# The cache copies of a decoder step: sixty DMA issues moved from ScalarE's queue into SyncE's load queue

## The chip, the cores and the metric

The kernel runs on one core of one Trainium2 chip. The metric is the device time of one execution in microseconds, the median of several; smaller is better. Engines: PE is TensorE, ACT ScalarE, DVE VectorE, POOL GpSimd, SP SyncE, which here only issues DMAs. SP and ACT each have a DMA queue of their own; both queues feed the same 16 DMA engines of the core.

## What is computed

One step of a Hymba-style decoder layer, in float32, on 512 prompt tokens and on 8 sample sequences of 8 new tokens, each with a cache of 2048 past keys and values:

```python
proj = jnp.einsum('btd,de->bte', x, w_in)                 # 1024 -> 4096
q, k, v, g_att, gb, gc, hh, g_conv = jnp.split(proj, ...)
o_att = _dilated_attention(q, k_all, v_all, offset)       # windows (128,1), (512,4), (2048,16)
att = o_att * jax.nn.silu(g_att)
u = gc * hh                                               # causal conv of width 3 over u
z = gb * y_conv * jax.nn.silu(g_conv)
out = jnp.einsum('bte,ed->btd', jnp.concatenate([att, z], -1), w_out)
y = _layer_norm(DEEPNORM_ALPHA * x + out, ln_g, ln_b)
new_k = k_all[:, n_all - keep:]                           # the cache, shifted by 8, is an output
new_v = v_all[:, n_all - keep:]
```

The last two lines matter here: the new caches are outputs, so all of the old cache but eight positions has to be moved from one place in device memory to another, although only part of it is used in the attention.

## The kernel before, in words

Products are made in three passes of split operands: each float32 operand is cast to a high part (ACT) and a remainder (DVE), and PE multiplies high x high, low x high, high x low. The input projection has 32 tiles of 128 output columns. Each tile of weights (`w_raw`, two slots of 128 x 1024 words, 0.524 MB) is loaded by `load_w` (L234 to L239), cast to `w_hi` by ACT (`split_hi`, L418 to L426) and split into `w_lo` by DVE (`split_lo`, L715 to L719). A slot is loaded again once `w_lo` of its tile is done, so `load_w(t)` waits for tile t - 2.

The work goes in four rounds, one for each pair of heads: tiles 0 to 2 come first, then eight tiles a round for three rounds (from tile 3, 11 and 19), then five in the last. Between its projections PE does the prompt's attention, the sample's scores on the loaded keys (`k_buf`, four pieces of 1.311 MB for a round, `load_k`), and the sample's sums over the loaded values (`v_buf`, ten pieces of 0.524 MB, `load_v`). Round i + 1's keys are loaded in the second half of round i, a round's values in its first half. `save_v` and `save_k` store new keys and values, 256, 32 and 288 KB a round, together 0.59 MB. In the last round SP also loads `w_out` in eight slabs of 0.524 MB (`load_wo`, L325), which ACT (`split_wo`, L570) and DVE (`split_wo_lo`, L849) split. Then comes the output projection over five tiles of tokens, in the order 0, 1, 2, sample, 3, each followed on DVE by the residual add (L1021, reading `x_res`), the statistics, and the normalisation (to L1043), and by a store of `y` from SP.

SP's program is one list of loads and stores in a fixed order (L255 to L380); each entry waits for the semaphores of its own buffer, and the entries behind it wait with it. ACT's program is also a fixed list (`act_round` L588, `act_last_round` L636, and the loop of square roots behind it). In it `copy_next` (L463) issues the next of sixty copies from device memory to device memory, with no SBUF in between: 24 of the unused part of the cache (`copy_rest`, 1.049 MB each), 16 of the used keys (`copy_k`, 1.311 MB) and 20 of the used values (`copy_v`, 1.049 MB). They depend on nothing, and nothing waits for them but the end of the program (L380). ACT issues four ahead of the rounds, eleven in each of three rounds, thirteen in the last round up to the last cast of a gate's input, seven beside the casts of the output projection's operand, and three in the loop of square roots. The issue stands in ACT's own instruction stream, so an issue that finds the DMA queue full holds up the ACT work behind it.

```python
            def load_w(tile):
                slot = tile % 2
                if tile >= 2:
                    sp.wait_ge(w_lo_done, tile - 1)
                sp.dma_start(w_raw[:, slot * 1024:(slot + 1) * 1024],
                             d["w_tiles"][tile * P:(tile + 1) * P, :]).then_inc(w_in[slot], 16)
```

Of the kernel before, what the change touches and what calls it, by code (L numbers as in the profile page):

```python
# [7 lines left out]
P = 128  # L8
# [20 lines left out]
NPAIR = DEC_BATCH // 2  # L29
# [43 lines left out]
def layer_step(nc, d):  # L73

    with ExitStack() as ctx:
# [157 lines left out]
        def _(sp):  # L233
# [30 lines left out]
            sp.dma_start(mask_s[:, :], d["mask_s"]).then_inc(small_in, 16)  # L264

            def save_v(i):
# [16 lines left out]
            load_w(4)  # L283
            load_k(0, 1)
            save_v(0)
            load_w(5)
            load_k(0, 2)
            load_k(0, 3)
            save_k(0)
            for i in range(NPAIR - 1):  # L290


                t0 = tile0(i)
                load_w(t0 + 3)
                for n in range(0, 3):
                    load_v(i, n)
                load_w(t0 + 4)
                for n in range(3, 6):
                    load_v(i, n)
                load_w(t0 + 5)  # L300
                for n in range(6, 8):
                    load_v(i, n)
                load_w(t0 + 6)
                for n in range(8, 10):
                    load_v(i, n)
                load_w(t0 + 7)
# [12 lines left out]
            load_w(W_TILES - 1)  # L319
            for n in range(2, 4):  # L320
                load_v(NPAIR - 1, n)


# [93 lines left out]
        def _(act):  # L417
# [21 lines left out]

            def short_runs(rows):  # L440

                if rows.shape[1] == K_SLOT:
                    rows = rows.rearrange("r (m n) -> (r m) n", m=2)
                return rows.rearrange("(r a) n -> a r n", a=16)

            def copy_rest(n):
                name = ("k_rest", "v_rest")[n % 2]
                rows = slice(n // 2 * 256, (n // 2 + 1) * 256)
                act.dma_start(short_runs(d[name + "_out"][rows, :]), short_runs(d[name][rows, :])).then_inc(copied, 16)

            def copy_k(i, c):
                rows = slice((K_PIECES * i + c) * P, (K_PIECES * i + c + 1) * P)
                act.dma_start(short_runs(d["k_used_out"][rows, :]), short_runs(d["k_used"][rows, :]))\
                    .then_inc(copied, 16)

            def copy_v(i, s):
                rows = slice((V_PIECES * i + 2 * s) * P, (V_PIECES * i + 2 * s + 2) * P)
                act.dma_start(short_runs(d["v_used_out"][rows, :]), short_runs(d["v_used"][rows, :]))\
                    .then_inc(copied, 16)

            copies = iter(range(2 * REST_ROWS + NPAIR * (K_PIECES + V_PIECES // 2)))

            def copy_next():  # L463

                n = next(copies)
                if n < 2 * REST_ROWS:
                    copy_rest(n)
                elif n < 2 * REST_ROWS + NPAIR * K_PIECES:
                    n -= 2 * REST_ROWS
                    copy_k(n // K_PIECES, n % K_PIECES)  # L470
                else:
                    n -= 2 * REST_ROWS + NPAIR * K_PIECES
                    copy_v(n // (V_PIECES // 2), n % (V_PIECES // 2))

            def stage_v(i):
# [28 lines left out]
            split_x(4)  # L504
            copy_next()
            copy_next()
            copy_q(0)
            split_hi(2)
            copy_next()
            rows_v(0)  # L510
            split_hi(3)
            copy_next()
            copy_kk(0)
# [74 lines left out]
            def act_round(i):  # L588
                t0 = tile0(i)
                copy_c(i, 0)  # L590
                copy_next()
                if i:
# [3 lines left out]
                split_hi(t0 + 2)  # L596
                copy_next()
# [4 lines left out]
                copy_next()  # L602
                exp_prompt(i, 2)
                split_hi(t0 + 4)
                copy_next()
                exp_gate(t0 + G_CONV, 0)
                move_prompt(i, 2)
                copy_next()
                exp_prompt(i, 3)
# [4 lines left out]
                move_prompt(i, 3)  # L614
                copy_next()
                split_hi(t0 + 6)
                copy_next()
                out_prompt(i)
                exp_gate(gate_tile(i), 0)
                rows_v(i + 1)  # L620
                copy_next()
                move_sample(i, 0)
# [4 lines left out]
                copy_q(i + 1)  # L627
                copy_next()
                split_hi(t0 + 8)
                copy_next()  # L630
                copy_kk(i + 1)
                copy_next()
                split_hi(t0 + 9)
                out_sample(i)

            def act_last_round(i):  # L636
                t0 = tile0(i)
                copy_c(i, 0)
                copy_next()
# [4 lines left out]
                copy_next()  # L644
                move_prompt(i, 0)
# [3 lines left out]
                split_hi(t0 + 3)  # L649
                copy_next()  # L650
                move_prompt(i, 2)
# [3 lines left out]
                split_hi(t0 + 4)  # L655
                copy_next()
                out_prompt(i)
                move_sample(i, 0)
                move_sample(i, 1)
                copy_next()  # L660
# [4 lines left out]
                copy_next()  # L665
                split_wo(2)
                split_wo(3)
                exp_gate(t0 + G_CONV, 1)
                copy_next()
                split_wo(4)  # L670
                split_wo(5)
                copy_next()
                exp_gate(gate_tile(i), 0)
                copy_next()
                split_wo(6)
                split_wo(7)
                copy_next()
# [4 lines left out]
                copy_next()  # L682
                copy_next()
                copy_next()
                for t in TOKEN_TILES[1:]:
                    if t == QT:
                        out_sample_turned(i)
                        split_sample()
                        copy_next()
                    else:  # L690
                        split_mix(1 + t)
                        copy_next()
                        copy_next()

# [4 lines left out]
            for t in range(QT + 1):  # L699
# [7 lines left out]
                nc.scalar.activation(std[0:rows, :], rstd[0:rows, :], ACT.Sqrt).then_inc(ln_sqrt, 1)  # L707
                if t < 3:
                    copy_next()

# [779 lines left out]
```

## Time and profile before

| | us |
|---|---|
| median of 3 runs (374.04 to 376.03) | 374.33 |
| the profiled execution's own time | 374.94 |
| its span in the trace | 373.1 |
| PE busy | 357.4 |
| DVE busy | 200.4 |
| ACT busy | 117.9 |
| DMA moved | 141.06 MB, mean 378 GB/s |

The span runs from the first to the last instruction of the trace; the execution's time holds some 1.8 us more. Busy time says how long an engine worked, not whether the end waited for it: for that one reads what ended each engine's idle time. "SPq" and "ACTq" rows are the issues of DMAs on those engines; the time of such a row is the time that the issue took, not the transfer. The DMA figure of a window is what the 16 engines moved in it. The rows that the prediction rests on stand two sections below.

### The profile page before, as it was taken

What the parts mean: (1) busy time and instruction counts of PE and PEld (TensorE: products, weight loads), DVE (VectorE), ACT (ScalarE), POOL (GpSimd) and SP (SyncE); (2) the same over time, 40 slices, a digit from 0 to 9 for tenths busy, and PEclk for the clock granted to TensorE, in tenths of its full rate; (3) what the DMA queues carried; (4) which work ended last, traced back from release to release, by engine and by line L of the source; (5) the groups of instructions that cost most, each with busy time, mean ns of one, the idle gap of its engine ahead of it and who ended that gap; (6) DMA issues with size and microseconds to landing.
All of it is one profiled execution on the core that took longest, in us unless ns stands there. A gap on an engine that the chain in (4) does not pass through costs nothing.

```text
span 373.1 us, 7697 instructions
## 1 busy us (share of the span) xinstructions
PE 357.4 (96%) x3268; PEld 313.3 (84%) x3268; DVE 200.4 (54%) x376; ACT 117.9 (32%) x236; POOL 11.8 (3%) x28
## 2 busy tenths in 40 slices
PE   7999999999999999999999999999999997999991
PEld 5999888899989888999898889998769985888780
DVE  3534446855134658551346585514447898185755
ACT  4433323442233324422332244222444643130100
POOL 0000000000100000001000000010000003000000
PEclk9999999999999999999999999999999998999997
DMA  7999999999999994999999979999999999999993
GB/s 276 408 422 418 419 417 417 384 380 412 399 403 420 374 320 184 383 408 408 392 413 409 387 285 375 419 422 406 416 416 416 416 409 338 368 316 382 382 374 130
DMA packets 34548, 141.06 MB, mean 378 GB/s; under 512 B 3409, under 2 KB 3793, under 8 KB 32465
## 3 DMA queue, kind: packets, MB, share of 16 engines
q1 hardware_dynamic: 18194, 73.46, 49.6%
q10 hardware_dynamic: 16320, 67.11, 47.0%
q8 instruction: 26, 0.43, 0.4%
q14 instruction: 8, 0.07, 0.0%
HBM read 135.80 MB, written 71.86 MB: 557 GB/s over the span
## 4 chain that ended last, share of the span: by engine, by line
PE 88%; DMA 6%; DVE 3%; ACT 1%; issue 1%; SPq 0%; ACTq 0%; DVEq 0%
PE pj_b L1052 10%; PE pj_a L1052 10%; PE pj_b L1054 9%; PE pj_b L1053 9%; PE pj_a L1053 8%; PE pj_a L1054 8%; PE sc L1176 5%; PE sc L1212 5%; DMA wo_raw<-in_w_out 4%; PE px L1370 3%; PE px L1371 3%; PE px L1372 3%; PE po L1155 3%; PE px L1125 3%; PE pt L1142 2%; DMA k_buf<-in_xT 2%
## 5 line engine op out<-in xcount | busy, mean ns | idle before, releaser
L1052 PE MATMUL pj_a<-x_hi,w_hi 128*128 128x288 f32 x256 | 78.8, 308 | 1.8 <-DVE x_lo L725 1.8
L1052 PE MATMUL pj_b<-x_hi,w_hi 128*128 128x288 f32 x256 | 78.6, 307 | 0.7 <-DVE mix L829 0.7
L1053 PE MATMUL pj_a<-x_lo,w_hi 128*128 128x288 f32 x256 | 75.6, 295 | 0.0
L1053 PE MATMUL pj_b<-x_lo,w_hi 128*128 128x288 f32 x256 | 75.5, 295 | 0.0
L1054 PE MATMUL pj_b<-x_hi,w_lo 128*128 128x288 f32 x256 | 75.3, 294 | 0.0
L1054 PE MATMUL pj_a<-x_hi,w_lo 128*128 128x288 f32 x256 | 75.3, 294 | 0.0
L1052 PEld LDWEIGHTS pj_a<-x_hi,w_hi 128*128 128x128 f32 x256 | 48.0, 187 | 10.8 <-issue 7.7
L718 DVE TENSOR_TENSOR w_lo<-w_raw,w_hi 128x1024 fp32r<-128x1024 f32 x32 | 39.1, 1223 | 25.2 <-ACT w_hi L426 25.2
L1052 PEld LDWEIGHTS pj_b<-x_hi,w_hi 128*128 128x128 f32 x256 | 48.0, 187 | 5.0 <-issue 2.4
L426 ACT CAST w_hi<-w_raw 128x1024 fp32r<-128x1024 f32 x32 | 33.5, 1046 | 57.3 <-PE pj_b L1054 44.8
L1054 PEld LDWEIGHTS pj_b<-x_hi,w_lo 128*128 128x128 f32 x256 | 48.2, 188 | 0.0
L1054 PEld LDWEIGHTS pj_a<-x_hi,w_lo 128*128 128x128 f32 x256 | 48.1, 188 | 0.0
L1053 PEld LDWEIGHTS pj_a<-x_lo,w_hi 128*128 128x128 f32 x256 | 48.1, 188 | 0.0
L1053 PEld LDWEIGHTS pj_b<-x_lo,w_hi 128*128 128x128 f32 x256 | 48.1, 188 | 0.0
L813 DVE RECIPROCAL rg<-rg 128x288 f32<-128x288 f32 x16 | 31.3, 1953 | 0.6
L778 DVE CUSTOM_DVE_ANT_0 p_pr<-px,mask_pr 128x512 f32<-128x512 f32 (+3 forms) x32 | 14.4, 487 | 20.5 <-PE px L1125 20.5
L520 ACT ACTIVATE p_pr<-p_pr,stat 128x512 f32<-128x512 f32 (+3 forms) x32 | 17.7, 555 | 22.1 <-DVE stat L778 22.1
L1370 PE MATMUL px<-wo,x_hi 128*128 128x512 f32 x48 | 19.6, 408 | 2.5 <-issue 2.5
L1212 PE MATMUL sc<-v_buf,pt_s 128*32 128x128 f32 x640 | 21.4, 275 | 0.0
L1176 PE MATMUL sc<-k_buf,q_bd 128*32 128x320 f32 x256 | 20.5, 439 | 0.0
L526 ACT COPY pt_pr<-pt 128x512 f32<-128x512 f32 (+3 forms) x32 | 12.0, 430 | 24.8 <-PE pt L1142 24.8
L1371 PE MATMUL px<-wo,x_hi 128*128 128x512 f32 x48 | 19.7, 410 | 0.0
(131 smaller groups left out, 421.5 us busy)
## 6 DMA issues: line engine op xcount, KB each, us to landing
k_buf<-in_k_used SPq DMA_DIRECT2D x16, 1280.0 KB, 13.2
v_buf<-in_v_used SPq DMA_DIRECT2D x40, 512.0 KB, 15.0
out_k_used_out<-in_k_used ACTq DMA_DIRECT2D x16, 1280.0 KB, 13.0
out_v_used_out<-in_v_used ACTq DMA_DIRECT2D x20, 1024.0 KB, 19.6
w_raw<-in_w_tiles SPq DMA_DIRECT2D x32, 512.0 KB, 9.6
out_k_rest_out<-in_k_rest ACTq DMA_DIRECT2D x12, 1024.0 KB, 11.9
out_v_rest_out<-in_v_rest ACTq DMA_DIRECT2D x12, 1024.0 KB, 12.1
wo_raw<-in_w_out SPq DMA_DIRECT2D x8, 512.0 KB, 16.9
```

The lines of the kernel that those rows point to most:

```text
L426: nc.scalar.copy(w_hi[:, c], w_raw[:, c]).then_inc(w_hi_done, 1)
L520: nc.scalar.activation(p, p, ACT.Exp, bias=negmax_pr[:, e:e + 1], scale=-1.0, accum_out=sum_pr[:, e:e + 1]).then_inc(pr_exp, 1)
L718: nc.vector.tensor_tensor(w_lo[:, c], w_raw[:, c], w_hi[:, c].bitcast(F32), ALU.subtract)\
L778: nc.vector.tensor_tensor_reduce(out=p_pr[:, e * SEQ:e * SEQ + w], in0=px[e][:, 0:w], in1=mask_pr[:, SEQ - w:], scale=-SCALE, scalar=BIG, ...
L813: nc.vector.reciprocal(rg[:, c], rg[:, c]).then_inc(g_step, 1)
L1052: nc.tensor.matmul(out, w_hi[:, w], x_hi[:, c], start=(k == 0), stop=False)
L1053: nc.tensor.matmul(out, w_hi[:, w], x_lo[:, c], start=False, stop=False)
L1054: return nc.tensor.matmul(out, w_lo[:, w], x_hi[:, c], start=False, stop=(k == KT - 1))
L1176: last = nc.tensor.matmul(sc[r * 32:r * 32 + 32, 0:K_COLS], q, k_buf[:, k0:k0 + K_COLS], start=(b == 0), stop=(b == 1 and not ends), skip_ ...
L1212: last = nc.tensor.matmul(sc[r * 32:r * 32 + 32, b * P:(b + 1) * P], pt_s[:, t * P + r * 32:t * P + r * 32 + 32], v_buf[:, v0:v0 + P], sta ...
L1370: nc.tensor.matmul(out, x_hi[:, tok], wo[:, hi], start=(n == 0), stop=False)
L1371: nc.tensor.matmul(out, x_hi[:, tok], wo[:, lo], start=False, stop=False)
```

## The change

All sixty copies are issued by SP, in its program order, instead of by ACT. The functions `short_runs`, `copy_rest`, `copy_k`, `copy_v`, `copy_next` and the iterator `copies` move from ACT's block to SP's with `act.dma_start` turned into `sp.dma_start`; the order of the copies, their shapes and their semaphore stay. Every `copy_next()` in ACT's program goes. In SP's program four stand ahead of the rounds, twelve in each of three rounds, six in the last round, and fourteen in the loop over the output's tiles.

```diff
             load_k(0, 1)
+            copy_next()
             save_v(0)
             load_w(5)
             load_k(0, 2)
+            copy_next()
             load_k(0, 3)
+            copy_next()
+            copy_next()
             save_k(0)
             for i in range(NPAIR - 1):
...
                 for n in range(0, 3):
                     load_v(i, n)
+                copy_next()
                 load_w(t0 + 4)
                 for n in range(3, 6):
                     load_v(i, n)
+                copy_next()
                 load_w(t0 + 5)
                 for n in range(6, 8):
                     load_v(i, n)
+                copy_next()
+                copy_next()
                 load_w(t0 + 6)
                 for n in range(8, 10):
                     load_v(i, n)
+                copy_next()
+                copy_next()
                 load_w(t0 + 7)
                 load_k(i + 1, 0)
+                copy_next()
                 load_w(t0 + 8)
                 load_k(i + 1, 1)
+                copy_next()
                 load_w(t0 + 9)
                 load_k(i + 1, 2)
+                copy_next()
+                copy_next()
                 save_v(i + 1)
                 load_w(t0 + 10)
                 load_k(i + 1, 3)
+                copy_next()
+                copy_next()
                 save_k(i + 1)
             load_w(W_TILES - 2)
             for n in range(0, 2):
                 load_v(NPAIR - 1, n)
+            copy_next()
             load_w(W_TILES - 1)
             for n in range(2, 4):
                 load_v(NPAIR - 1, n)
+            copy_next()
...
             load_wo(1)
             load_v(NPAIR - 1, 6)
             load_v(NPAIR - 1, 7)
+            copy_next()
             sp.wait_ge(k_used, pieces + 3)
             load_wo(2)
             load_v(NPAIR - 1, 8)
             load_v(NPAIR - 1, 9)
+            copy_next()
             sp.wait_ge(k_used, pieces + 4)
             load_wo(3)
             load_wo(4)
+            copy_next()
             sp.wait_ge(k_saved, 16 * NPAIR)
             sp.wait_ge(v_saved, 16 * NPAIR)
             sp.wait_ge(pr_pv, QT * NPAIR)
             load_wo(5)
             load_wo(6)
+            copy_next()
             sp.wait_ge(s_masked, K_PIECES * NPAIR)
             load_wo(7)
...
                 sp.dma_start(x_res[0:rows, t % 2 * 1024:(t % 2 + 1) * 1024],
                              d["x_rows"][y_rows(t), :]).then_inc(res_in[t % 2], 16)
+                for _ in range((0, 4, 4, 4, 2)[t]):
+                    copy_next()
                 if t >= 1:
                     sp.wait_ge(ln_done, t)
```

## Rows read from the trace of the kernel before

**Rows 1.** The page: busy us (share of the span) x instructions.

```profile
PE 357.4 (96%) x3268; PEld 313.3 (84%) x3268; DVE 200.4 (54%) x376; ACT 117.9 (32%) x236; POOL 11.8 (3%) x28
```

**Rows 2.** Windows: us, PE, PEld, DVE, ACT, POOL busy, clock, DMA share, GB/s.

```profile
104.02:178.56 74.54, 74.54 (x761) 66.78 (x759) 37.59 (x77) 23.93 (x52) 2.27 (x5) 1.00 0.93 362
178.56:253.11 74.55, 74.55 (x761) 66.80 (x760) 37.60 (x77) 23.93 (x52) 2.28 (x5) 1.00 0.99 387
253.11:300.00 46.89, 45.35 (x465) 39.36 (x464) 26.23 (x61) 20.57 (x45) 0.38 (x2) 1.00 1.02 415
310.00:315.00 5.00, 4.15 (x11) 3.31 (x12) 4.90 (x8) 1.05 (x1) 0.96 (x1) 0.66 1.04 338
323.60:335.00 11.40, 11.40 (x51) 9.20 (x50) 7.15 (x12) 3.57 (x6) 0.00 (x0) 1.00 0.99 318
335.00:365.00 30.00, 30.00 (x130) 23.06 (x128) 18.70 (x31) 1.77 (x5) 0.00 (x0) 1.00 1.01 377
```

**Rows 3.** Waits of PE from 255 to 312 us: total, times, longest.

```profile
PE px L1370 <- issue: 2.5, 1, 2.5
```

**Rows 4.** Timeline of ACT and DVE at the split of `w_out`: start, us, what, idle before.

```profile
296.79 1.05 ACT L572 CAST wo<-wo_raw 128x1024 fp32r<-128x1024 f32 x1 [3.07 <-DMA wo_raw<-in_w_out]
296.79 0.58 ACTq L458 DMA_DIRECT2D out_v_used_out<-in_v_used  x1
...
307.29 1.05 ACT L572 CAST wo<-wo_raw 128x1024 fp32r<-128x1024 f32 x1 [1.70 <-DMA wo_raw<-in_w_out]
...
297.87 1.23 DVE L852 TENSOR_TENSOR wo<-wo_raw,wo 128x1024 fp32r<-128x1024 f32 x1 [0.51 <-ACT wo L572]
```

**Rows 5.** Timeline of PE, ACT and DVE in the output projection.

```profile
323.67 0.39 PE L1229 MATMUL pt<-ident,y_pad 128*128 128x128 f32 x2
...
325.36 0.44 ACT L568 COPY att_s<-pt 64x64 f32<-64x64 f32 x2 [4.98 <-issue]
...
326.29 1.36 ACTq L458 DMA_DIRECT2D out_v_used_out<-in_v_used  x1
...
330.00 1.28 DVE L1021 SCALAR_TENSOR_TENSOR y_t<-x_res,px 128x512 f32<-128x512 f32 x2
...
363.70 0.69 DVE L1021 SCALAR_TENSOR_TENSOR y_t<-x_res,px 128x512 f32<-128x512 f32 x1 [4.14 <-DMA x_res<-in_x_rows]
365.16 0.69 DVE L1021 SCALAR_TENSOR_TENSOR y_t<-x_res,px 128x512 f32<-128x512 f32 x1 [0.78 <-PE px L1372]
```

**Rows 6.** Timeline of SP's issues, and PE's start of tile 7.

```profile
21.34 0.33 SPq L238 DMA_DIRECT2D w_raw<-in_w_tiles  x1
...
40.32 0.33 SPq L238 DMA_DIRECT2D w_raw<-in_w_tiles  x1
...
68.41 0.40 PE L1052 MATMUL pj_a<-x_hi,w_hi 128*128 128x288 f32 x1
...
147.60 0.33 SPq L238 DMA_DIRECT2D w_raw<-in_w_tiles  x1
...
163.04 0.33 SPq L238 DMA_DIRECT2D w_raw<-in_w_tiles  x1
...
309.22 1.53 SPq L368 DMA_DIRECT2D x_res<-in_x_rows  x2
...
335.53 0.34 SPq L373 DMA_DIRECT2D out_y<-y_t  x1
...
352.21 0.59 SPq L368 DMA_DIRECT2D x_res<-in_x_rows  x1
...
370.09 0.34 SPq L376 DMA_DIRECT2D out_y<-y_t  x1
```

**Rows 7.** What SP waited for: us in total, times, longest.

```profile
SPq L238 <- DVE w_lo L718: 186.8, 29, 11.2
```

**Rows 8.** The page: DMA issues, KB each, median us to landing.

```profile
k_buf<-in_k_used SPq DMA_DIRECT2D x16, 1280.0 KB, 13.2
```

**Rows 9.** Tile `x_res`, the two loads issued between 309 and 311 us.

```profile
DMA to landing us min/median/max: 10.4/11.6/12.8
```

More of the change, by code:

```diff
@@ L264, in _, with short_runs, copy_rest, copy_k @@
             sp.dma_start(mask_s[:, :], d["mask_s"]).then_inc(small_in, 16)
+            def short_runs(rows):
+                if rows.shape[1] == K_SLOT:
+                    rows = rows.rearrange("r (m n) -> (r m) n", m=2)
+                return rows.rearrange("(r a) n -> a r n", a=16)
+            def copy_rest(n):
+                name = ("k_rest", "v_rest")[n % 2]
+                rows = slice(n // 2 * 256, (n // 2 + 1) * 256)
+                sp.dma_start(short_runs(d[name + "_out"][rows, :]), short_runs(d[name][rows, :])).then_inc(copied, 16)
+            def copy_k(i, c):
+                rows = slice((K_PIECES * i + c) * P, (K_PIECES * i + c + 1) * P)
+                sp.dma_start(short_runs(d["k_used_out"][rows, :]), short_runs(d["k_used"][rows, :]))\
+                    .then_inc(copied, 16)
+            def copy_v(i, s):
+                rows = slice((V_PIECES * i + 2 * s) * P, (V_PIECES * i + 2 * s + 2) * P)
+                sp.dma_start(short_runs(d["v_used_out"][rows, :]), short_runs(d["v_used"][rows, :]))\
+                    .then_inc(copied, 16)
+            copies = iter(range(2 * REST_ROWS + NPAIR * (K_PIECES + V_PIECES // 2)))
+            def copy_next():
+                n = next(copies)
+                if n < 2 * REST_ROWS:
+                    copy_rest(n)
+                elif n < 2 * REST_ROWS + NPAIR * K_PIECES:
+                    n -= 2 * REST_ROWS
+                    copy_k(n // K_PIECES, n % K_PIECES)
+                else:
+                    n -= 2 * REST_ROWS + NPAIR * K_PIECES
+                    copy_v(n // (V_PIECES // 2), n % (V_PIECES // 2))
             def save_v(i):
@@ L438, in _ @@
             split_hi(1)
[L440 to L473, printed above, removed]
             def stage_v(i):
@@ L504, in _ @@
             split_x(4)
-            copy_next()
-            copy_next()
             copy_q(0)
             split_hi(2)
-            copy_next()
             rows_v(0)
             split_hi(3)
-            copy_next()
             copy_kk(0)
@@ L590, in act_round @@
                 copy_c(i, 0)
-                copy_next()
                 if i:
@@ L596, in act_round @@
                 split_hi(t0 + 2)
-                copy_next()
                 move_prompt(i, 0)
@@ L601, in act_round @@
                 move_prompt(i, 1)
-                copy_next()
                 exp_prompt(i, 2)
                 split_hi(t0 + 4)
-                copy_next()
                 exp_gate(t0 + G_CONV, 0)
                 move_prompt(i, 2)
-                copy_next()
                 exp_prompt(i, 3)
@@ L614, in act_round @@
                 move_prompt(i, 3)
-                copy_next()
                 split_hi(t0 + 6)
-                copy_next()
                 out_prompt(i)
@@ L620, in act_round @@
                 rows_v(i + 1)
-                copy_next()
                 move_sample(i, 0)
@@ L627, in act_round @@
                 copy_q(i + 1)
-                copy_next()
                 split_hi(t0 + 8)
-                copy_next()
                 copy_kk(i + 1)
-                copy_next()
                 split_hi(t0 + 9)
@@ L638, in act_last_round @@
                 copy_c(i, 0)
-                copy_next()
                 out_sample_turned(i - 1)
@@ L643, in act_last_round @@
                 split_hi(t0 + 2)
-                copy_next()
                 move_prompt(i, 0)
@@ L649, in act_last_round @@
                 split_hi(t0 + 3)
-                copy_next()
                 move_prompt(i, 2)
@@ L655, in act_last_round @@
                 split_hi(t0 + 4)
-                copy_next()
                 out_prompt(i)
@@ L659, in act_last_round @@
                 move_sample(i, 1)
-                copy_next()
                 split_wo(0)
@@ L664, in act_last_round @@
                 move_sample(i, 2)
-                copy_next()
                 split_wo(2)
@@ L668, in act_last_round @@
                 exp_gate(t0 + G_CONV, 1)
-                copy_next()
                 split_wo(4)
                 split_wo(5)
-                copy_next()
                 exp_gate(gate_tile(i), 0)
-                copy_next()
                 split_wo(6)
                 split_wo(7)
-                copy_next()
                 exp_gate(gate_tile(i), 1)
@@ L681, in act_last_round @@
                 out_sample(i)
-                copy_next()
-                copy_next()
-                copy_next()
                 for t in TOKEN_TILES[1:]:
@@ L688, in act_last_round @@
                         split_sample()
-                        copy_next()
                     else:
                         split_mix(1 + t)
-                        copy_next()
-                        copy_next()
             for i in range(NPAIR - 1):
@@ L707, in _ @@
                 nc.scalar.activation(std[0:rows, :], rstd[0:rows, :], ACT.Sqrt).then_inc(ln_sqrt, 1)
-                if t < 3:
-                    copy_next()
         @block.vector
```

## The prediction

> **What bounds the kernel now.** I read the page first: PE is busy for 357.4 of 373.1 us [rows 1]. It idles mainly ahead of the first products and behind the last one, so a change that touches only DMA issues can win little and can lose much. Then the windows: in the second and third round PE is busy for the whole stretch, at full clock, while the DMA engines are busy for 0.93 and 0.99 of it and move 362 and 387 GB/s; in the last round they move 415 GB/s at a share of 1.02 [rows 2]. So the 16 DMA engines are the second, nearly full resource, and the question is which transfer comes late when their order changes.
>
> Next, the waits of PE from 255 us on: the longest is 2.5 us ahead of the first output product [rows 3]. The timeline says what stands behind it: ACT casts the `w_out` slabs as they land, the fourth at 296.79 us after waiting 3.07 us for its DMA and the last at 307.29 us after 1.70 us, and DVE, which makes the low parts, runs on almost without a pause from 297.87 us, where it had idled 0.51 us [rows 4]. Four us after the last landing PE starts the output. **The landing of `wo_raw` is the one place ahead of the output where DMA sets the end.** The second is the tail: the last tile's first residual add starts at 363.70 us, 4.14 us after DVE was ready, when `x_res` lands; its second half starts at 365.16 us, when PE is done [rows 5]. The difference, less one add of 0.69 us, is 0.77 us of slack for that load.
>
> My sum is made against the profiled run, 374.94 us (span 373.1 and 1.84 outside it). The median of the three runs is 374.33, 0.61 lower; I carry the sum over to the median. About 0.5% (1.9 us) is what a measurement of this kernel can tell from no change.
>
> **What is removed from ACT.** Sixty issues at 0.58 us [rows 4], 35 us of its queue. Up to 309 us that gives nothing: PE has no idle time in the rounds, and the waits of rows 3 and 4 are for DMA. In the output ACT's issues do block it: `att_s` stood 4.98 us behind copies and ran at 325.36 us [rows 5]. PE's transpose before it ends at about 324.1 us [rows 5], so `att_s` moves up 1.2 us; the cast of the last token tile no longer stands behind an issue of 1.36 us [rows 5], another 0.8 us by the same chain. DVE's first add, now at 330.00 us, and the first `y` store, now at 335.53 us [rows 5, 6], come **2.0 us earlier**. That moves nothing by itself, since PE is busy through to 365 us; it only starts the tail's transfers earlier.
>
> **What is added to SP.** The same sixty issues, 35 us. SP waits 186.8 us for `w_lo` alone [rows 7], so they lie beside waiting, but every one stands ahead of later loads, and each load now lands behind every copy issued before it. Four covers, checked one by one:
> - *k and v loads* are issued half a round and more ahead of their matmuls; a few us are covered.
> - *Stores of k and v* gate only the next round's writes to `qk` and `v_rows`, a round later.
> - *w tiles in the first round.* From the issue of tile 4 at 21.34 us to tile 7, issued at 40.32 us [rows 6], the queue gets 8.19 MB of loads and stores and five copies (5.24 MB). At 415 and 381 GB/s (below) that is 19.7 + 13.8 = 33.5 us: tile 7 lands at about 57.4 us, with 1.6 us to start and 1 us to land. PE starts that tile at 68.41 us [rows 6], so 11 us, less cast and subtraction (1.05 and 1.23 us), are left: nothing. (The 2.6 us are an estimate: the last y store, alone on the engines, was issued at 370.09 us [rows 6] and ended the span 3.0 us later, of which its 0.524 MB take 1.3; the other 1.7 us I raise somewhat for a busy queue.)
> - *w tiles later* have the same cover or more, as long as the queue doesn't fall behind from round to round.
>
> **The rate decides that.** A round holds 8 w, 10 v and 4 k loads and the stores: 4.19 + 5.24 + 5.24 + 0.59 = 15.27 MB (a k load is 1280 KB, 1.311 MB, [rows 8], and a k copy as much; a tile of 128 x 1024 words is 0.524 MB). The third round's twelve copies are all of k, 12 x 1.311 = 15.73 MB. Together 31.0 MB in 74.55 us is 416 GB/s, as much as the kernel ever moved: **that round has no reserve**. Before, a load and a copy were in flight together nearly always, from two queues. In one queue a copy has its neighbours in order. What a copy then costs no row shows. The nearest rows: with both queues busy the rate is 415 GB/s; from 323.6 to 335 us, when SP has nothing in flight (its last two loads, issued by 309.22 + 1.53 us, took 12.8 us at most), copies alone make 318 GB/s [rows 2, 6, 9]. Four copies in twelve stand singly between loads, eight in pairs. I take 415 for the single ones, and for the pairs the middle, 367, since each pair has loads at both ends: a third of the bytes at 415 and two thirds at 367 make **381 GB/s; bounds 318 and 415.** The Trainium skill, "DMA: Bandwidth & Descriptors", section "Issuing engines are not separate DMA queues", says that issuing from several engines "will only save the time on the sequencer it takes to initiate the DMA"; by that rule the rate stays 415, and the sum below would be 373.8 us instead of 376.6.
>
> **Sum up to `w_out`.** I count from 163.4 us: the two steps issued from 147.60 us on hold 2.88 MB each, 13.9 us at 415 with 1.6 us to start, so the queue has just drained when the step of 163.04 us comes [rows 6]. From there to the last `w_out` slab the program issues 30.02 MB of loads and stores and 27.26 MB of copies (24 to 45).
> - At 415 for all: 57.28 MB, 138.0 us, and 1 us of landing: 302.4 us, and a pause or two of the queue make it some 303.5. Ahead of 307.29 by 3.8 us. DVE can use only the 0.51 us that it idled [rows 4], as its own work then fills the time up to the output: **-0.5 us**.
> - At 381: 72.3 + 71.5 = 143.8 us, so 308.2 us, **0.9 us late**. The fourth slab stands 10.5 us ahead of the last (two copies, four slabs), so 297.7 against 296.79: also late by 0.9. DVE's chain has no reserve from there on, so PE starts the output **+0.9 us** later.
> - At 318: 72.3 + 85.7 = 158.0 us, so 322.4 us: **+15 us**, and the first two rounds add some 4 us.
>
> **Sum of the tail.** SP issues four copies by 312 us, then waits for `ln_done`; the engines empty them by about 325 us and idle until the first `y` store, at 335.53 - 2.0 + 0.9 = 334.4 us. Then it issues without a gap that matters: y0, x_res of tile 2, four copies, y1, the sample's x_res, four copies, y2, the last x_res: 2.88 MB and 8.39 MB, 11.27 MB in one queue. Before, the last x_res passed the copies in its own queue, and landed 11.5 us after its issue at 352.21 us [rows 5, 6]. Now it lands behind eight of them. The row nearest in mixture is this stage itself, 377 GB/s from 335 to 365 us [rows 2]: 29.9 us, so 334.4 + 1.6 + 29.9 + 1.0 = 366.9 us. The two adds (some 1.3 us) then end at 368.2 us instead of 365.16 + 0.69 = 365.85: **+2.3 us, in which the 0.9 us of PE is contained**, not added. Bounds: at 415 the load lands at 364.2 us, PE (at 366.1) decides, and +0.9 is left; with copies at 318, 8.39 MB take 26.4 us and the loads 6.9: 370.3 us, +5.8. The last two copies (2.1 MB, 5.6 us) and y3 are through by 373 us, before the last y store, which comes after the normalisation and is 2.3 us later too; they cost nothing unless copies are slow.
>
> **Sum:** 0 from ACT, +0.9 from `w_out`, taken up in the +2.3 from the tail: 377.2 us for the profiled run, **376.6 us** on the median.
>
> **Rivals.**
> - *No difference (0.33).* Copies in one queue keep 415 GB/s, and the tail does too. `w_out` gives 0.5 us, the x_res arrives with PE: 374.33 - 0.5 = **373.8 us**, up to 376.2 with a tail between. For it: two queues busy do move 415, and the engines need not be in step, so that one may load while another copies. Against it: the 318 GB/s of copies alone [rows 2]. The Trainium skill's rule on issuing engines ("DMA: Bandwidth & Descriptors", the section named above) would have it come out so.
> - *Slow copies all along (0.13).* At 318 GB/s the third round asks 36.8 + 49.5 = 86.3 us of 74.55. The queue fills, SP stands in an issue, w tiles come late, and PE waits every tile at the round's end. 15 to 19 us: **389 to 393 us**. Against it: singles and pairs stand between loads.
> - *Faster (0.11).* The one mechanism: `w_out` lands earlier, so that PE's gap of 2.5 us shrinks and the clock holds. The granted clock was 0.66 from 310 to 315 us [rows 2], right after that gap, so 1.7 us of the 5 were lost; the shorter gaps of the last round, 46.89 - 45.35 = 1.54 us in all up to 300 us, left it at 1.00 [rows 2]. With the 0.51 us that is 2.2 us, **372.1 us**. It decides only if a gap of 2.0 us no longer costs the clock and the tail runs at 415. Against it: DVE's own work keeps the gap near 2 us.
>
> **How the numbers follow.** Forecast, 0.43: slower by 2 to 6 us, likeliest 376.6. The range reaches from the faster case to well into the slow one, 372.8 to 386: below lies about half of the faster case, above about all of the slowest. Faster by over 0.5% (under 372.5): 0.11; within 0.5%: 0.33; slower (over 376.2): 0.56. Most of the chance is of one sign, but the likeliest value lies near the limit, so "same" keeps a third.
>
> **What would show it.** Right: all DMA on one queue; DMA engines with pauses between 322 and 334 us; first `y` store about a us earlier; the last x_res landing at 366 to 367 us and DVE waiting for it; the casts of `w_out` within 2 us of before; PE without waits in the rounds. Wrong: w casts waiting for their DMA in the third round (the slow rival), the last add still released by PE (no difference), or the window of 310 to 315 us at full clock (faster).

## The result, and the profile after

The change is **slower**: 382.39 us, median of six runs (380.59 to 384.61), against 374.28 us for the kernel before beside it; ratio 1.0206, interval 1.0169 to 1.0242. The profiled execution took 380.59 us, the lowest of the six (span 378.6): the sums below are made against it, 5.65 us over the profiled execution of before. The 1.8 us up to the median are in no trace of this run; a slower execution of the same kernel stands in experiment 5.

The page of the changed kernel says that one DMA queue (q1) now carries 140.57 MB, 95.3% of the time of the 16 engines; its line of busy times stands below. PE worked 1.1 us longer than before [rows 1] in a span that is 5.5 us longer: the loss is waiting.

```profile
PE 358.5 (95%) x3268; PEld 314.6 (83%) x3268; DVE 200.2 (53%) x376; ACT 117.2 (31%) x236; POOL 11.0 (3%) x28
```

Windows of the changed kernel (columns as in rows 2):

```profile
104.02:178.56 74.54, 74.54 (x760) 66.79 (x759) 37.59 (x77) 23.75 (x52) 2.28 (x5) 1.00 1.00 395
178.56:253.11 74.55, 74.55 (x760) 66.80 (x759) 37.58 (x77) 23.75 (x52) 2.28 (x5) 1.00 1.02 404
253.11:300.00 46.89, 45.35 (x464) 39.35 (x463) 24.11 (x58) 19.31 (x43) 0.38 (x2) 1.00 1.02 415
...
305.00:310.00 5.00, 5.00 (x22) 5.00 (x23) 4.90 (x6) 2.34 (x4) 0.00 (x0) 0.50 0.21 84
310.00:315.00 5.00, 5.00 (x92) 4.11 (x92) 4.97 (x7) 2.79 (x6) 0.00 (x0) 0.97 0.04 9
...
320.00:334.00 14.00, 14.00 (x63) 11.28 (x62) 7.65 (x13) 3.48 (x6) 0.00 (x0) 1.00 0.78 262
334.00:370.00 36.00, 31.83 (x137) 24.46 (x135) 17.62 (x30) 1.78 (x5) 0.00 (x0) 0.98 0.99 339
```

Read it from the top. The rounds carry twelve copies instead of eleven at 395 and 404 GB/s, and PE has no idle time in them. The first loss is around 300 us; from 305 to 315 the DMA engines, full there before (1.04 from 310 to 315 us [rows 2]), stand at 0.21 and 0.04. SP is then in a wait of 18.8 us for PE's last sums over the values (`sc`) before it loads `ln_gb`, and the copies of the tail stand behind that entry of its program; in the kernel before SP had the same wait, but ACT went on issuing copies. The second loss is behind 334 us.

The chain that ended last, from 280 us on (start, us, what), shows both places: a slab of `w_out` that took 17.21 us, and an `x_res` that took 17.42 us.

```profile
281.83 17.21 DMA wo_raw<-in_w_out
299.06 1.06 ACT wo L592
300.14 1.22 DVE wo L843
...
304.24 0.47 DVE mix L820
304.75 0.61 PE pj_b L1043
305.36 0.24 PE pj_b L1044
...
313.15 0.44 PE px L1361
...
352.54 17.42 DMA x_res<-in_x_rows
369.98 1.28 DVE y_t L1012 x2
```

The first place: the fourth slab is cast at 299.06 instead of 296.79 us [rows 4]. DVE works in program order, so the reciprocal of the gate and the mixing behind it are late too, and PE waits for the mixing. From 255 to 318 us, PE's longest wait is no longer the one of rows 3 but

```profile
PE pj_b L1043 <- DVE mix L820: 3.4, 1, 3.4
```

Right behind this gap the granted clock is 0.50 (1.2 GHz) from 305 to 310 us, and a matmul of the gate's product takes 0.24 us in the chain (from one start to the next; 0.13 us in the kernel before). In the kernel before, the same mixing ran 2.27 us earlier (timeline of DVE):

```profile
301.97 0.46 DVE L829 TENSOR_TENSOR mix<-pj_b,rg 128x288 f32<-128x288 f32 x1
```

There the gap and the low clock came one step later, ahead of and in the output projection [rows 2, 3]. So PE starts the output at 313.15 us instead of 310.85, **2.3 us late**, but then at full clock: without a gap, its 31.83 us from 334 us on end at 365.8, 0.7 us behind the kernel before (365.1). By themselves the late slabs would have cost 0.7 us in this run.

The second place is SP's timeline in the output (issues only), and DVE's last residual add:

```profile
313.98 0.90 SPq L425 DMA_DIRECT2D x_res<-in_x_rows  x2
314.92 2.61 SPq L284 DMA_DIRECT2D out_v_used_out<-in_v_used  x4
334.02 0.35 SPq L432 DMA_DIRECT2D out_y<-y_t  x1
334.41 0.43 SPq L425 DMA_DIRECT2D x_res<-in_x_rows  x1
334.89 2.96 SPq L284 DMA_DIRECT2D out_v_used_out<-in_v_used  x4
...
341.93 5.32 SPq L284 DMA_DIRECT2D out_v_used_out<-in_v_used  x4
352.14 0.35 SPq L432 DMA_DIRECT2D out_y<-y_t  x1
352.54 0.79 SPq L425 DMA_DIRECT2D x_res<-in_x_rows  x1
```

```profile
369.98 1.28 DVE L1012 SCALAR_TENSOR_TENSOR y_t<-x_res,px 128x512 f32<-128x512 f32 x2 [8.55 <-DMA x_res<-in_x_rows]
```

The last `x_res` is issued as early as before (352.54 against 352.21 us [rows 6]) but lands after 17.4 us instead of 11.5, behind eight copies of its own queue. DVE idles 8.55 us for it, PE is done 4 us before, and both halves of the last add start at 369.98 us: they end at 371.26 instead of 365.85, **5.4 us late**, which is the span's 5.5.

The Trainium skill, "DMA: Bandwidth & Descriptors", section "Queues, rings and completion order", says that each DMA engine takes the descriptors of a ring in the order of the ring; this tail agrees: with no copies ahead of it the same load takes 4.3 us (third experiment), with them 17.4.

### The profile page after: what moved, and what is told of

The parts are those of the page before. It is cut to its first block, busy times and chain, and to the rows that moved or that the text cites. A ratio compares the mean times of both kernels' runs of the same rounds, so it can differ in the third digit from the quotient of the medians.

```text
span 378.6 us, 7697 instructions
## 1 busy us (share of the span) xinstructions
PE 358.5 (95%) x3268; PEld 314.6 (83%) x3268; DVE 200.2 (53%) x376; ACT 117.2 (31%) x236; POOL 11.0 (3%) x28
## 3 DMA queue, kind: packets, MB, share of 16 engines
q1 hardware_dynamic: 34514, 140.57, 95.3%
## 4 chain that ended last, share of the span: by engine, by line
PE 78%; DMA 11%; SPq 5%; DVE 4%; ACT 1%; issue 0%; DVEq 0%
PE pj_b L1043 10%; PE pj_a L1043 9%; PE pj_b L1045 8%; PE pj_b L1044 8%; PE pj_a L1044 8%; PE pj_a L1045 8%; DMA x_res<-in_x_rows 5%; DMA wo_raw<-in_w_out 5%; PE sc L1203 5%; PE sc L1167 5%; PE px L1116 3%; PE po L1146 2%; PE px L1361 2%; PE px L1363 2%; PE px L1362 2%; SPq L253 2%
## 5 line engine op out<-in xcount | busy, mean ns | idle before, releaser
L1043 PE MATMUL pj_b<-x_hi,w_hi 128*128 128x288 f32 x256 | 79.8, 312 | 3.5 <-DVE mix L820 3.4
L1044 PE MATMUL pj_b<-x_lo,w_hi 128*128 128x288 f32 x256 | 76.6, 299 | 0.0
L1045 PE MATMUL pj_b<-x_hi,w_lo 128*128 128x288 f32 x256 | 76.3, 298 | 0.0
L1043 PEld LDWEIGHTS pj_b<-x_hi,w_hi 128*128 128x128 f32 x256 | 49.1, 192 | 7.9 <-DVE mix L820 3.7
L1044 PEld LDWEIGHTS pj_b<-x_lo,w_hi 128*128 128x128 f32 x256 | 49.2, 192 | 0.0
L1045 PEld LDWEIGHTS pj_b<-x_hi,w_lo 128*128 128x128 f32 x256 | 49.2, 192 | 0.0
L1361 PE MATMUL px<-wo,x_hi 128*128 128x512 f32 x48 | 19.1, 397 | 0.0
L1203 PEld LDWEIGHTS sc<-v_buf,pt_s 128*32 128x32 f32 x640 | 16.3, 109 | 3.3 <-issue 3.3
```

The lines of the kernel that those rows point to most:

```text
L1043: nc.tensor.matmul(out, w_hi[:, w], x_hi[:, c], start=(k == 0), stop=False)
L1044: nc.tensor.matmul(out, w_hi[:, w], x_lo[:, c], start=False, stop=False)
L1045: return nc.tensor.matmul(out, w_lo[:, w], x_hi[:, c], start=False, stop=(k == KT - 1))
L1203: last = nc.tensor.matmul(sc[r * 32:r * 32 + 32, b * P:(b + 1) * P], pt_s[:, t * P + r * 32:t * P + r * 32 + 32], v_buf[:, v0:v0 + P], sta ...
L1361: nc.tensor.matmul(out, x_hi[:, tok], wo[:, hi], start=(n == 0), stop=False)
```

## The experiments

Two theories. **Order**: the copies lose time only where a needed load stands behind them in the one queue, at two places, the slabs and the last `x_res`; placed elsewhere they cost nothing. **Rate**: one queue moves copies too slowly wherever they stand. The first four expectations take the two places of Order apart, as the "w_out theory" and the "tail theory". Ratios are to the kernel before, run on the same chip; beside experiments 1 to 4 it took 375.70 us.

**1 and 2. Each part alone.** In the first, ACT issues the last fourteen copies (`act_copy`; one of them a step later than before) and SP the first 46; in the second the reverse.

```diff
# tail on ACT
-                for _ in range((0, 4, 4, 4, 2)[t]):
-                    copy_next()
...
                 out_sample(i)
+                for n in range(46, 50):
+                    act_copy(n)
```

> The first 46 copies stay in SP's queue as in the change, the last 14 go back to ACT's queue, beside the output projection as before. Tail theory (the last x_res behind eight copies in one queue is what the change costs; the 2.3 us that PE starts the output later are given back by the clock): 373.5 to 376 us, the fourth w_out slab still lands at about 299 us and PE starts the output at about 313 us, but the last x_res lands at 364 to 365 us. w_out theory (the copies that stand ahead of the w_out slabs in the last round cost the time): at least 377 us, as the start of the output is as late as in the change. Rate theory (copies in one queue are slower wherever they stand): 377 to 380 us, as 46 of 60 copies are still in SP's queue.

> The other half: the first 46 copies from ACT at the places of the kernel before, the last 14 in SP's loop over the output's tiles as in the change. Tail theory: 379 to 384 us, w_out lands as before or a little sooner (the last slab at 305 to 308 us), the last x_res at 368 to 371 us. w_out theory: 374 to 376 us. Rate theory: 375 to 378 us, as 14 of 60 copies are in SP's queue.

Measured: 1.0049 (1.0016 to 1.0083) with the tail on ACT, 1.013 (1.0091 to 1.0168) with only the tail on SP. Both halves lose, and together nearly as much as the change; the tail is the larger. The first, 377.53 us, lies above the tail theory's range, though the kernel before was 1.4 us slower beside it too; its interval stands above 1, so the slabs have a part. The second, 380.98 us, lies where the tail theory had it and outside both others. The windows of the tail and DVE's timeline at the last `x_res`, with the tail on ACT and then on SP:

```profile
320.00:334.00 14.00, 14.00 (x63) 11.28 (x62) 7.22 (x11) 2.09 (x4) 0.00 (x0) 1.00 1.03 348
334.00:366.00 32.00, 32.00 (x139) 24.92 (x138) 18.86 (x32) 3.27 (x7) 0.00 (x0) 1.00 1.02 366
```

```profile
367.23 1.28 DVE L1038 SCALAR_TENSOR_TENSOR y_t<-x_res,px 128x512 f32<-128x512 f32 x2 [4.64 <-DMA x_res<-in_x_rows]
```

```profile
320.00:334.00 14.00, 14.00 (x63) 11.28 (x62) 7.91 (x13) 3.48 (x6) 0.00 (x0) 1.00 0.59 197
334.00:366.00 32.00, 31.58 (x136) 24.24 (x134) 17.34 (x29) 1.78 (x5) 0.00 (x0) 1.00 1.00 331
```

```profile
370.72 1.29 DVE L1021 SCALAR_TENSOR_TENSOR y_t<-x_res,px 128x512 f32<-128x512 f32 x2 [8.64 <-DMA x_res<-in_x_rows]
```

The same bytes: from SP the engines stand idle for 0.41 of the time ahead of the first `y` store, as the next copies stand in the program behind that store's wait for `ln_done`, and then they are slower. In the first kernel the slabs are late (the fourth is cast at 300.4 us) and PE waits 4.3 us for the mixing. Its last `x_res` lands at 367.2 us, not at 364 to 365, but 11.0 us after its issue, as before the change (11.5): it is issued late, not held behind copies. In the second the fourth slab is cast at 297.2, close to before.

**3. No copies in the tail.** The last fourteen copies are left out, so part of the new value cache is not written.

> The change without the last 14 copies: they are left out, so part of new_v_sample is not written. Tail theory: 373 to 375.5 us; the last x_res lands within 5 us of its issue, PE decides the last add (365 to 366 us). w_out theory: 377 us or more, as nothing up to the output is changed. Rate theory: 376 to 380 us.

Measured: 1.0035 (1.0012 to 1.0059). The last `x_res` lands at 357.0 us, 4.3 after its issue, and PE releases the last add again, at 366.04 us against 365.16 in [rows 5]. The median, 376.73 us, is again above the tail theory's range, by about what the kernel before was slower beside it. What is left over the kernel before, 0.35%, goes with the slabs: PE's wait for the mixing is still 3.8 us.

**4. The tail's copies in another order**, seven early.

```diff
-                for _ in range((0, 4, 4, 4, 2)[t]):
+                for _ in range((0, 7, 4, 0, 3)[t]):
```

> The change with the 14 copies of the tail set out as 7, 4, 0, 3 instead of 4, 4, 4, 2 over the tiles 1 to 4: three more fill the pause of the DMA engines ahead of the first y store, and none stands between the sample's x_res and the last x_res. All copies are in SP's queue. Tail theory: the last x_res stands behind four copies fewer of those issued after 340 us and lands at 359 to 362 us, so PE decides the last add: 374 to 377 us; the sample's x_res comes later (355 to 358 us), which costs nothing as DVE then waits for PE anyway. w_out theory and rate theory: 380 to 384 us, as in the change.

Measured: 1.0076 (1.0052 to 1.01): better than the change, but short of what was expected. The last `x_res` came at 362.9 us, 0.9 us past the expected range; the sample tile's, for which I had expected 355 to 358 us, came at 360.6, 18.1 us after its issue, and DVE's work on that tile then held the last adds until 367.48:

```profile
360.64 0.68 DVE L1012 SCALAR_TENSOR_TENSOR y_t<-x_res,pt 64x512 f32<-64x512 f32 x1 [7.88 <-DMA x_res<-in_x_rows]
```

So every load of the tail has its own due time. Here one queue moved 360 GB/s from 334 to 366 us, so 331 to 339 is no property of SP's queue as such.

**5. The change again**, beside the next three.

> The change itself once more, on the chip on which the next three kernels run, so that they can be set beside it. Both theories: ratio to the kernel before 1.017 to 1.024 (it was 1.0206), the last x_res lands 10 to 13 us after the last x_res of the kernel before, and the fourth w_out slab is cast at 298 to 300 us. A ratio under 1.012 would say that the chip, and not the order of the transfers, made much of the difference.

Measured: 1.0184 (1.0124 to 1.0243). In its trace the fourth slab is cast only at 301.4 us (expected 298 to 300), PE waits 5.2 us for the mixing, and the last `x_res` lands at 372.9 us, 9.2 us behind that of [rows 5] (expected 10 to 13): the same two places, each later than in the first trace of the change.

**6. Slabs first.** All copies stay on SP; the four between the slabs and two more go behind the last slab, where the engines stood idle, and the other twelve (the expectation says eight) stand 5, 3, 0, 4, so that few are ahead of the late loads.

```diff
             load_v(NPAIR - 1, 7)
-            copy_next()
...
             load_v(NPAIR - 1, 9)
-            copy_next()
...
             load_wo(4)
-            copy_next()
...
             load_wo(6)
-            copy_next()
             sp.wait_ge(s_masked, K_PIECES * NPAIR)
             load_wo(7)
+            for _ in range(6):
+                copy_next()
...
-                for _ in range((0, 4, 4, 4, 2)[t]):
+                for _ in range((0, 5, 3, 0, 4)[t]):
```

> All copies stay on the one queue. The four copies that stood between the w_out slabs and two more are issued behind the last slab, and the eight copies left over stand 5, 3, 0, 4 behind the second to fifth x_res, less the two that came forward. Order theory (what is late is late because copies stand ahead of it in its queue): the fourth slab is cast at about 293 us instead of 299, TensorE's wait for DVE's mixing (3.4 us) is gone, its output projection starts at about 310 us, the last x_res lands at 356 to 362, and the time is 373 to 376.5 us, ratio 0.995 to 1.004. Rate theory (one queue moves the copies too slowly, wherever they stand): the bytes are the same, so the time stays at 378 us or more, ratio over 1.01.

Measured: **0.9943** (0.9912 to 0.9973), under the lower end of what I expected and faster than the kernel before. The rate theory falls: one queue, the same bytes, 2.4% less time than the change beside it. PE's wait for the mixing is 0.4 us; the fourth slab was cast at 297.6 us, not at 293; the last `x_res` lands at 355.3, and PE releases the last add:

```profile
297.63 1.05 ACT L590 CAST wo<-wo_raw 128x1024 fp32r<-128x1024 f32 x1 [2.79 <-DMA wo_raw<-in_w_out]
...
364.43 0.69 DVE L1010 SCALAR_TENSOR_TENSOR y_t<-x_res,px 128x512 f32<-128x512 f32 x1 [4.81 <-PE px L1361]
```

**7. Copies alone, from two queues.**

```diff
-                for _ in range((0, 4, 4, 4, 2)[t]):
+                for _ in range((0, 7, 0, 0, 0)[t]):
...
                 out_sample(i)
+                for n in range(53, 60):
+                    act_copy(n)
```

> The last fourteen copies in one block ahead of the output's stores, seven from the load queue behind the second x_res and seven from ScalarE behind its last piece of the last round. It measures copies with nothing beside them, from two queues at once. If a single queue is what holds copies at 318 to 348 GB/s when they run alone, two together reach 390 GB/s or more between 320 and 332 us. If it is the copies themselves, the rate stays at 310 to 355 GB/s. Of the time: under 380 us by either.

The window in which copies run alone from both queues; then the same for SP's queue in experiment 4 and ACT's in experiment 1, after their last load has landed and ahead of the first store:

```profile
324.50:334.00 9.50, 9.50 (x43) 7.68 (x42) 7.79 (x13) 3.48 (x6) 0.00 (x0) 1.00 1.01 339
```

```profile
321.00:334.00 13.00, 13.00 (x58) 10.46 (x58) 7.00 (x12) 3.48 (x6) 0.00 (x0) 1.00 1.01 322
```

```profile
327.00:339.00 12.00, 12.00 (x54) 9.64 (x53) 7.29 (x13) 3.16 (x4) 0.00 (x0) 1.00 1.02 325
```

The engines are busy throughout, at 339 GB/s from both queues, 322 from SP alone and 325 from ACT alone (318 in [rows 2]). That is far from the 390 GB/s that I expected of two queues if the single queue were the limit: it is the copies, more than the number of queues. The timelines of SP and DVE in experiment 7:

```profile
315.85 17.31 SPq L284 DMA_DIRECT2D out_v_used_out<-in_v_used  x5
333.89 5.61 SPq L432 DMA_DIRECT2D out_y<-y_t  x1
...
366.85 1.29 DVE L1032 SCALAR_TENSOR_TENSOR y_t<-x_res,px 128x512 f32<-128x512 f32 x2 [26.06 <-DMA x_res<-in_x_rows]
```

The time missed what I wrote for either case: 391.97 us, one run. The third `x_res` needed 27 us, and PE waited 13.7 us for the accumulators that DVE could not empty. It is the order theory at its dearest; I had not counted that a full queue also holds SP's own issues.

**8. No two copies in a row** in the rounds: in each pair one copy moves ahead of a v or k load.

> In the rounds of the change no two copies stand next to each other in the queue any more (the four pairs of a round are pulled apart by one load each); the rest is as in the change. Pairs theory (two copies in a row run at about 370 GB/s, one between loads at about 415): the rate from 104 to 253 us rises from 400 to 410 GB/s or more, the fourth slab is cast at 294.5 to 297.5 instead of 299, TensorE's wait for the mixing shrinks to under 2 us, and the time is 378.5 to 381, ratio 1.011 to 1.017, since the last fourteen copies are untouched. Single-queue theory (the queue sets the rate, whatever the order): the rate stays within 3 GB/s of 400, the slab at 298.5 to 299.5, ratio 1.018 to 1.024.

Measured: 1.0136 (1.0074 to 1.0199), within reach of both theories. The rate of the third round is 409 GB/s against 403 in the change beside it, that of the second 392 in both; the fourth slab is cast at 298.3 us, 3.1 us earlier than in the change beside it but later than the pairs theory asks. Inconclusive: the intervals of the two times overlap.

**9 to 11. The two halves of the reordering**, each alone, and both again. The first leaves the four copies between the slabs where they are; the second moves them behind the last slab and leaves the tail at 4, 4, 4, 2.

```diff
# tail only
             load_wo(7)
+            for _ in range(2):
+                copy_next()
...
-                for _ in range((0, 4, 4, 4, 2)[t]):
+                for _ in range((0, 5, 3, 0, 4)[t]):
# slabs only
             load_wo(7)
+            for _ in range(4):
+                copy_next()
```

> One half of the reordering that made the change faster than the kernel before: the four copies between the w_out slabs stay where the change puts them, and only the fourteen behind the last slab are placed anew (two ahead of the output's loads, then 5, 3, 0, 4). Order theory: the fourth slab is still cast at 298 to 300 us with a wait for the mixing of 3 to 5 us, the last x_res lands by 363, the time is 0.3 to 0.8% over the kernel before (ratio 1.001 to 1.008), so that the tail's order alone was worth over 1%. Rate theory (the order is of no matter): ratio 1.015 or more.

> The other half: the four copies are issued behind the last w_out slab, and the fourteen of the tail stand as in the change (4, 4, 4, 2). Order theory: the fourth slab is cast at 293 to 295 us and DVE's mixing holds TensorE by under 1 us, but the last x_res still lands at 365 to 371 and sets the end: ratio 1.009 to 1.017. If the w_out slabs were the main loss, the ratio falls under 1.006. Rate theory: 1.015 or more.

> Both halves together once more, with more rounds, on one chip with the halves: it was 0.9943 [0.9912, 0.9973]. Order theory: the two halves add up, so that the time saved against the change is the sum of what each saves, and the ratio is 0.992 to 1.000. If the first measurement owed its half per cent to the chip it ran on, the ratio is 1.000 to 1.004.

Measured: 1.0015 (0.9978 to 1.0052) with the tail's order alone, 1.0099 (1.0069 to 1.013) with the slabs' alone, 0.9939 (0.9904 to 0.9974) with both. ACT's fourth cast and DVE's last add with the tail's order alone, then with the slabs' alone:

```profile
301.27 1.05 ACT L594 CAST wo<-wo_raw 128x1024 fp32r<-128x1024 f32 x1 [5.41 <-DMA wo_raw<-in_w_out]
...
368.26 0.69 DVE L1014 SCALAR_TENSOR_TENSOR y_t<-x_res,px 128x512 f32<-128x512 f32 x1 [4.80 <-PE px L1365]
```

```profile
294.61 1.05 ACT L590 CAST wo<-wo_raw 128x1024 fp32r<-128x1024 f32 x1 [1.50 <-DMA wo_raw<-in_w_out]
...
367.53 1.29 DVE L1010 SCALAR_TENSOR_TENSOR y_t<-x_res,px 128x512 f32<-128x512 f32 x2 [8.43 <-DMA x_res<-in_x_rows]
```

Each cure takes away its own wait and leaves the other: the releaser of the last add is PE in the first and the DMA in the second. Ten of the measurements make a table:

| ratio to before | tail as in the change | tail reordered, on ACT or left out |
|---|---|---|
| four copies between the slabs | 1.0206, 1.0184 | 1.0049, 1.0035, 1.0015 |
| none there, or on ACT | 1.013, 1.0099 | 0.9943, 0.9939, 0.9935 |

(Experiments 4, 7 and 8 stand outside it.) From 1.0195, the mean of the change's two, the tail's order saves 0.018 and the slabs' 0.0096; together 0.0276 if they add, measured 0.0256 (0.9939), the same within the intervals.

**12. Both, and the pairs of the rounds pulled apart** (the last 0.9935 of the table).

> Both halves, and the pairs of copies in the rounds pulled apart by one load each. Order theory: the rounds feed TensorE without a stall either way and the slabs already come in time, so the ratio is the same as with both halves alone, within 0.003. Pairs theory: 5 GB/s more in the rounds bring the slabs in 1 to 3 us earlier and take what is left of the waits ahead of the output projection, ratio lower by 0.002 to 0.006.

Measured: 0.9935 (0.9907 to 0.9964), the same as with both halves: the pairs do not matter for the time.

Where the better version wins against the kernel before, in one trace: in experiment 11 the fourth slab is cast at 294.28 instead of 296.79 us [rows 4], so DVE mixes 1.22 us earlier than before (301.97), the last `x_res` lands at 354.6 us, and PE alone releases the last add, again 1.21 us earlier than in [rows 5]. Its rows on DVE:

```profile
300.75 0.46 DVE L818 TENSOR_TENSOR mix<-pj_b,rg 128x288 f32<-128x288 f32 x1
...
363.95 0.69 DVE L1010 SCALAR_TENSOR_TENSOR y_t<-x_res,px 128x512 f32<-128x512 f32 x1 [4.81 <-PE px L1361]
```

The span is 1.2 us shorter, as these rows say (371.9 us); the medians differ by 1.6 us, and what makes the rest is not shown. Experiment 6 wins by another way: there the mixing runs 0.84 us later than before (302.81 us) and PE starts the output 0.85 us later (311.70), but the clock from 310 to 315 us is 1.00 instead of 0.66 [rows 2], and the last add comes 0.73 us earlier. So the reordering takes away what the change lost, in both traces; why it also gains 0.6% on the kernel before is shown only in part.

## Why the prediction came out as it did

The sign and the two places were right, and the median lies in the range, but the range was wide: the forecast in words, slower by 2 to 6 us, was exceeded (8.1 us in the medians), and the likeliest value was 5.8 us low. Of these, 3.4 us are in the profiled run (380.59 against 377.2); the others are that the median lies 1.8 us above that run, where I had carried it 0.6 below. Step by step:

- **ACT freed: 0 us.** Right. The first `y` store came at 334.02 us (predicted 334.4), 1.5 us earlier than before although PE had started the output 2.3 us later, and nothing ended earlier for it. That the two numbers agree so well is partly luck. The chain behind PE's transpose became 2.3 us shorter, near the 2.0 of the sum; but the transpose was only 0.7 us late (324.40 against 323.67 us [rows 5], 0.9 in the sum) because the full clock gave back 1.6 of the 2.3 us, which I had not counted on. I also had SP issue the four copies by 312 us; it issued them from 314.92 us on, behind its wait for PE. That cost nothing, as the engines still stood idle for part of the time ahead of the first `y` store (0.78 from 320 to 334 us).
- **Rounds hold, copies at 381 GB/s.** Near. By the same estimate, from 163.4 us to the last slab's cast at 308.98, the 30.02 MB at 415 leave 72.3 us for 27.26 MB of copies: 377 GB/s. PE has no stall in the rounds, so the slow rival falls. The split into single copies and pairs stays open: pulling the pairs apart gave 409 against 403 GB/s in the third round of experiment 8, but 408 against 406 in experiment 12, and no time.
- **`w_out` +0.9 us: mis-sized, +2.3.** The last slab came 1.7 us later than before (predicted 0.9) and the fourth 2.3, as it stood 9.9 us ahead of the last instead of 10.5. The step's second half failed too: I had PE late by what DVE's chain is late, ahead of the output. The wait moved a step forward, to the mixing, grew to 3.4 us and took the low clock with it into the gate's product. I also named the clock from 310 to 315 us as the sign of the faster rival; it was 0.97, and only because the low clock had come earlier. Of PE's 2.3 us, 0.7 were left at its end, as the full clock gave back the rest, and in the profiled run they are covered by the tail, as I wrote; but with the slabs cured the first `y` store comes at 330.73 instead of 334.02 us, so the tail's chain starts earlier and the last `x_res` lands at 367.53 instead of 369.98 us: that is 2.5 us of what experiment 10 saves, some 1%.
- **Tail +2.3 us: mis-sized, +5.4. This is the term that failed.** The wait was the one I named, the last `x_res` behind eight copies of its own queue, but I took 377 GB/s, the rate of this stage before, for the 11.27 MB between the first `y` store and the last `x_res`. It was 339: the same sum with it, 334.0 + 1.6 + 33.2 + 1.0 = 369.8 us, and the load landed at 369.98. The slow bound, with copies at the 318 GB/s of copies alone, was 370.3 and was the better choice. That four copies in a row in one queue move as copies alone do, while before the change another queue's loads and stores lay beside them, would explain it, but it is not shown: experiment 4 reached 360 GB/s in this stage from the same queue.
- **The rival "no difference"** did not come; it would follow from the Trainium skill's rule, "DMA: Bandwidth & Descriptors", section "Issuing engines are not separate DMA queues", that several issuing engines save only the time to start a transfer. For the rate in the rounds the runs agree: 395 and 404 GB/s from one queue, 362 and 387 from two [rows 2]. For the time of the tail they do not: the last fourteen copies alone, moved from ACT's queue to SP's, cost 1.3% (experiment 2), because there the loads stand behind them.
- **The faster rival** did not happen in the change. Its reordered form reached 0.994, but not by the rival's mechanism, a shorter gap of PE by which the clock holds: the gap ahead of the output stayed at 2.5 us in experiments 6 and 11; in 11 the slabs came earlier and the clock fell, in 6 they came later and it held.

Open: why the tail's rate differs (331 GB/s in experiment 2, 360 in experiment 4, both from SP with the DMA engines full), and with it the cause of 3.1 of the 5.4 us of the tail.

## What to carry to other kernels

One DMA queue in place of two need not cost bandwidth, but it turns every independent transfer into a predecessor of the loads behind it: list the loads that something waits for, and look how many megabytes stand ahead of each. Put the transfers that nobody waits for where the engines would stand idle, and not behind a wait of the issuing engine: here six copies moved behind the last slab, and the other twelve set 5, 3, 0, 4 around the late loads, turned +2% into -0.6%, on one queue.

## What the runs showed of the hardware that was not expected

- Copies from device memory to device memory, with nothing beside them, make 318 to 339 GB/s, from either queue or both, with the DMA engines busy for 0.99 or more; with loads between them, also in one queue, 404 to 415 (third and last round of the change).
- A gap of 2.5 us of PE ahead of the output projection did not always cost the clock: in experiments 6 and 10 the granted clock was 1.00 from 305 to 315 us behind it, in experiments 11 and 12 it was 0.67 and 0.66 from 310 to 315 us.
